# Sample attention over paged keys: key pages turned in 32x32 blocks by VectorE in place, and two loops of gate tiles regrouped beside the eight batches

## The chip, the cores and the metric

One core of one Trainium2 chip runs the whole program. The metric is device time in microseconds, as the median of several runs. A run of the same kernel in which nothing has changed can differ by a few microseconds.

## What is computed

One decoder layer for 256 prompt tokens and for 8 sample batches of 4 tokens. The part that matters here is the block attention of the sample tokens over a paged cache (8 pages of 128 keys, 8 heads of 128, four blocks of 256 keys of which each query keeps three), and the two gated projections that follow.

```python
gate = jnp.einsum('bthd,bnhd->bthn', qq.astype(jnp.float32), kbar)   # kbar: mean key of each block
gate = jnp.where(past_blk, gate, -jnp.inf)
_, top = lax.top_k(gate, topk)                                       # 3 of the 4 past blocks
...
s = (jnp.einsum('bthd,bthnkd->bthnk', qq, kg).astype(jnp.float32)
     - slopes[None, None, :, None, None] * dist.astype(jnp.float32))
s = jnp.where(ok, s, -jnp.inf)
p = jax.nn.softmax(s.reshape(B, qb, H, -1), axis=-1).reshape(s.shape)
return jnp.einsum('bthnk,bthnkd->bthd', p.astype(vg.dtype), vg).astype(q.dtype)
...
u = jax.nn.sigmoid(g_m) * (h_m @ W['w_proj_m']) + jax.nn.sigmoid(g_a) * (h_a @ W['w_proj_a'])
x = x + u @ W['w_out']
```

## The kernel before, in words

All 288 token columns are kept transposed in SBUF, and weights stream past them. Each matrix product is done to nearly float32 accuracy from two rounded halves: ScalarE copies 128 columns of weights rounded (`hi`, L690), VectorE subtracts to get the remainder (`lo`, L1131), and TensorE runs 16 x 3 products of 288 columns (`tile`, L1854: hi with both halves of x, L1867 and L1868, then the remainder, L1875). Such a tile is called a full tile; one over 8 instead of 16 row blocks (`half_tile`, L2132, lines L2138, L2139, L2142) is a half tile. Two rounded and two remainder buffers alternate, so the rounded copy of a tile waits for the last but one tile to end.

Weights land in three raw buffers of 2 MB (`load`, L456 to L459, all on SyncE's queue, in the order written). A raw buffer is free when VectorE has taken the remainders of both its halves (L1132). Buffer 0 carries gate weights during this stage; buffers 1 and 2 form a ring of four quarters for cache pages (`pages`, L498 to L504: two pages of 512 KB per quarter, over all 128 partitions). A quarter holds keys of a batch, then values of the same batch, then keys of the next batch; `kv_read` is raised by TensorE when a quarter has been read, and SyncE waits for it before the next pages.

The stage of interest has two loops. **Sample batches** (`d_batch`, TensorE L2151, ScalarE L913, VectorE L1445): for each of 8 batches TensorE runs a full memory-gate tile, the row transposes of the previous batch, then page by page 8 transposes (L1883) of 128x128 keys and 8 score products (L1879), with copies out of PSUM shared by ScalarE (L898) and VectorE (L1457); then the second gate tile, a half tile of the memory projection, the transposes of the probabilities, another half tile, and the value products (L2201, recorded as L1879). The softmax with the choice of blocks is on VectorE (L1460 to L1484) and ScalarE (L928). **Attention gates** (`ga_body`, TensorE L2211): 8 turns of two full gate tiles and two half tiles of the attention projection, each with a sigmoid on VectorE (`gate_sig`, L1426, add and reciprocal) and a sum into u (`ga_tail`, L1516). After it the output projection (`wo`) starts on the finished u.

The order within each engine is written out by hand; engines meet only through semaphores.

```python
def pages(b, r, cache, read_before):
    hold(sp, kv_read[r], read_before)
    for n in range(2):
        page = sp.value_load(ptab[0:1, ds(b * PAGES + (2 * r + n), 1)], min_val=0, max_val=N_PHYS - 1)
        sp.dma_start(ring(r)[:, n * H * DH:(n + 1) * H * DH],
                     cache[0, ds(page, 1)].rearrange("a t h d -> (a t) (h d)")).then_inc(kv_landed[r], 16)
```

Of the kernel before, what the change touches and what calls it, by code (L numbers as in the profile page):

```python
# [8 lines left out]
I32 = mybir.dt.int32  # L9
ACT = mybir.ActivationFunctionType  # L10
# [28 lines left out]
UNIT = KT * 256  # L39
CONST = dict(ident=128, cadd=384, cdist=384, sadd=32, tri=128, tris=32, lastp=128, lasts=32,  # L40
# [4 lines left out]
def constants():  # L45
# [28 lines left out]
    r = np.arange(NS)  # L74
    h, t = r // TS, r % TS
    dec = np.full((NS, PAST + OWN + NS), NEG, np.float32)
    dec[:, :PAST] = -slope[h][:, None] * (PAST + t[:, None] - np.arange(PAST)[None])
    own = np.arange(TS)[None]
    dec[:, PAST + OWN:PAST + NS] = np.where(own <= t[:, None], -slope[h][:, None] * (t[:, None] - own), NEG)
    return blob, np.tile(dec, (GROUPS, 1))  # L80
# [86 lines left out]
def build(nc, a, o):  # L167
# [9 lines left out]
    p_ga = Phase(plan, 8, [two] * 2, 4, 4, (0, 1))  # L177
# [14 lines left out]
    with ctx:  # L192
# [87 lines left out]
        top[0] += 3 * 4 * 2 * NT  # L280
        pX, pXT = put("a_P", [P, 2, 384]), put("a_PT", [P, 2, 384])
# [3 lines left out]


        dtab = put("d_table", [P, PAST + OWN + NS])
        ptab = put("d_pages", [1, NB * PAGES], I32)
        moba_end = top[0]
        top[0] = s0 + 4 * (2 * H * NS + H * P)  # L290
        KTb = [put(f"d_KT{n}", [P, 4, P]) for n in range(2)]
        qpad = put("d_qpad", [P, H * (NS + TS)])
        gs, geq, pen = put("d_gate", [P, BLOCKS]), put("d_eq", [P, BLOCKS]), put("d_pen", [P, BLOCKS])
        dmn, dmx, dsum = put("d_min", [P, 1]), put("d_max", [P, 1]), put("d_sum", [P, 1])
        dp_at = top[0]
        DP = put("d_P", [P, PAST + NS])
        KTb2 = [at(f"d_KT2{n}", [P, 4, P], dp_at + n * 4 * 4 * P) for n in range(2)]
        PT = at("d_PT", [P, PAGES, P], dp_at)
        PTown = put("d_PT_own", [NS, P])
        hrow = put("d_hrow", [P, 2 * P])  # L300
        hsd = put("d_h", [P, H, NS])
        assert top[0] <= s0 + 4 * KT * NT
        top[0] = s0 + 4 * KT * NT
        pm_w = put("w_pm_raw", [P, H * 256])
        assert top[0] <= moba_end - 4 * (PAST + OWN + NS) - 4 * NB * PAGES


        U = at("x_um", [P, KT, NT], xT_at)
# [60 lines left out]
        def sems(prefix, names):  # L369
# [24 lines left out]
        (a_s1, a_x, a_p, a_pn, a_ptr, a_ptc, a_pv, a_tmp, a_hi, a_lo, a_ktr, a_kc, a_vtr, a_vc, a_ks, a_vs, a_vcp) = sems(  # L394
            "a_", "scores x_ready p_ready p_scaled p_transposed pt_copied pv tmp_ready h_hi h_lo k_transposed k_copied "
            "v_transposed v_copied k_stored v_stored v_sample_copied")
        (d_tab, d_pg, d_q, d_tr, d_ss, d_kta, d_ktd, d_sc, d_sm, d_p, d_pn, d_ptr, d_ptc, d_pv, d_va, d_ht, d_h,
         d_hi, d_lo) = sems("d_", "table_in pages_in q_ready k_transposed scores_done k_copied_even k_copied_odd scores_of_batch "
            "exponents_ready p_ready p_scaled p_transposed pt_copied pv "
            "h_rows h_transposed h_ready h_hi h_lo")  # L400
        x_u, x_uhi, x_ulo, x_out, x_back = sems("x_", "u_ready u_hi u_lo stored loaded_again")
        kv_landed = [sem(f"pages_landed{r}") for r in range(4)]
        kv_read = [sem(f"pages_read{r}") for r in range(4)]
# [10 lines left out]
        y_ms, y_ln, y_r0, y_r = range(1, 5)  # L414
        block = ctx.enter_context(nc.Block())
# [25 lines left out]
        def pa_src(j):  # L441
            return src256(p_ga.slot(1), j)[:, 0:H]
# [6 lines left out]
        def _(sp):  # L449
# [33 lines left out]
            sp.dma_start(dtab[:], a["dec"]).then_inc(d_tab, 16)  # L483
# [14 lines left out]
            def pages(b, r, cache, read_before):  # L498

                hold(sp, kv_read[r], read_before)  # L500
                for n in range(2):
                    page = sp.value_load(ptab[0:1, ds(b * PAGES + (2 * r + n), 1)], min_val=0, max_val=N_PHYS - 1)
                    sp.dma_start(ring(r)[:, n * H * DH:(n + 1) * H * DH],
                                 cache[0, ds(page, 1)].rearrange("a t h d -> (a t) (h d)")).then_inc(kv_landed[r], 16)  # L504
# [1932 lines left out]
```

## Time and profile before

| what | us |
|---|---|
| median of three runs | 2093.78 |
| the runs | 2094.08, 2093.78, 2090.11 |
| span of the profiled execution, first to last instruction | 2090.8 |
| stage of the eight sample batches | about 512 to 810 |
| stage of the attention gates | about 810 to 964 |

The profiled execution has no other time than its span on the page; the runs are timed from outside it. Engines are named as in the profile: PE is TensorE's products, PEld its weight loads, DVE VectorE, ACT ScalarE, POOL GpSimd, SP SyncE. A float32 product of the small kind appears as two records, so "x16" of L1879 in the chain is 8 products. A busy engine in the chain of waits is what the end waited for at that moment.

### The profile page before, as it was taken

Reading aid. Unit: us, or ns where it says so; the run is one execution under the profiler, and the core shown is the slowest. Engines: PE = TensorE matmul, PEld = TensorE weight load, DVE = VectorE, ACT = ScalarE, POOL = GpSimd, SP = SyncE. Lnnn points to the kernel's source line nnn. Section 1 sums busy time; section 2 is a strip of 40 time slices with the busy share of each in tenths; the row PEclk is TensorE's granted clock in tenths of the full one; section 3 lists DMA queues with packets and bytes.
Section 4 is the critical chain, followed back from the end, with each engine's and each line's share of the span. In section 5 each row is a group of like instructions: output and inputs, shape, how many; then the busy total and the mean of one; then the engine's idle time right before and its main releaser. Section 6 shows DMA issues by size and latency. Waiting matters only on the chain.

```text
span 2090.8 us, 40528 instructions
## 1 busy us (share of the span) xinstructions
PE 2025.4 (97%) x16322; PEld 1940.8 (93%) x16322; DVE 1236.5 (59%) x1500; ACT 778.0 (37%) x951; POOL 174.4 (8%) x195
## 2 busy tenths in 40 slices
PE   6999999999999999999999989999999999999997
PEld 6988989998888889999998789999999999999997
DVE  6365456444655756666665586666644566666444
ACT  4243334344333333333443443333333333333333
POOL 4010101110000000000830050000000000000000
PEclk8999999999999999999999999999999999999998
DMA  8435636454888785656464634555455554544552
GB/s 269 149 94 161 203 112 195 137 185 163 300 296 323 283 310 196 192 179 213 144 214 155 212 121 161 163 168 169 142 168 164 190 162 160 160 160 155 167 166 100
DMA packets 305637, 384.82 MB, mean 184 GB/s; under 512 B 6162, under 2 KB 278834, under 8 KB 304770
## 3 DMA queue, kind: packets, MB, share of 16 engines
q1 hardware_dynamic: 300178, 365.62, 52.8%
q0 software_dynamic: 4896, 18.13, 2.8%
q8 instruction: 50, 0.82, 0.2%
q10 hardware_dynamic: 496, 0.11, 0.0%
q14 instruction: 17, 0.14, 0.0%
HBM read 370.96 MB, written 12.88 MB: 184 GB/s over the span
## 4 chain that ended last, share of the span: by engine, by line
PE 88%; DVE 3%; ACT 3%; DMA 2%; POOL 2%; issue 1%; ACTq 0%; DVEq 0%; SPq 0%; POOLq 0%
PE bank L1867 20%; PE bank L1868 19%; PE bank L1875 19%; PE bank L1879 6%; PE bank L1883 5%; PE bank L2378 5%; PE bank L2377 4%; PE bank L2382 4%; DMA raw<-w_in_dram 2%; ACT w_hi L690 2%; PE bank L2138 1%; PE bank L2139 1%; PE bank L2142 1%; DVE w_lo L1131 1%; POOL f_sum L653 1%
## 5 line engine op out<-in xcount | busy, mean ns | idle before, releaser
L1131 DVE TENSOR_TENSOR w_lo<-raw,w_hi 128x2048 fp32r<-128x2048 f32 (+2 forms) x289 | 608.7, 2109 | 475.6 <-ACT w_hi L690 468.5
L1867 PE MATMUL bank<-xn_hi,w_hi 128*128 128x288 f32 x3120 | 850.7, 300 | 16.4 <-DVE xn_lo L1579 5.6
L1868 PE MATMUL bank<-xn_lo,w_hi 128*128 128x288 f32 x3120 | 844.2, 297 | 0.0
L690 ACT ACTIVATE w_hi<-raw 128x2048 fp32r<-128x2048 f32 (+2 forms) x289 | 504.2, 1746 | 671.0 <-PE bank L1875 453.2
L1867 PEld LDWEIGHTS bank<-xn_hi,w_hi 128*128 128x128 f32 x3120 | 590.8, 189 | 28.4 <-issue 12.8
L1868 PEld LDWEIGHTS bank<-xn_lo,w_hi 128*128 128x128 f32 x3120 | 590.3, 189 | 0.1
L1875 PE MATMUL bank<-xn_hi,w_lo 128*128 128x288 f32 x3120 | 446.7, 296 | 2.5 <-DVE w_lo L1131 2.5
L1875 PEld LDWEIGHTS bank<-xn_hi,w_lo 128*128 128x128 f32 x3120 | 426.0, 189 | 2.7 <-DVE w_lo L1131 2.7
L2377 PE MATMUL bank<-f_hi,w_hi 128*128 128x288 f32 x704 | 191.4, 296 | 0.0
L2378 PE MATMUL bank<-f_lo,w_hi 128*128 128x288 f32 x704 | 190.9, 297 | 0.0
L2377 PEld LDWEIGHTS bank<-f_hi,w_hi 128*128 128x128 f32 x704 | 132.5, 188 | 0.1
L2378 PEld LDWEIGHTS bank<-f_lo,w_hi 128*128 128x128 f32 x704 | 132.5, 188 | 0.0
L2382 PE MATMUL bank<-f_hi,w_lo 128*128 128x288 f32 x704 | 103.1, 294 | 0.0
L2382 PEld LDWEIGHTS bank<-f_hi,w_lo 128*128 128x128 f32 x704 | 96.4, 188 | 0.0
L1741 DVE RECIPROCAL f_e<-f_e 128x288 f32<-128x288 f32 x44 | 85.9, 1953 | 1.5
L1883 PE MATMUL bank<-consts,raw 128*128 128x128 f32 x608 | 81.8, 278 | 0.9 <-DVE d_qpad L1446 0.9
L1883 PEld LDWEIGHTS bank<-consts,raw 128*128 128x128 f32 x608 | 65.6, 140 | 13.4 <-issue 12.3
L1457 DVE COPY d_KT<-bank 128x512 f32<-128x512 f32 x64 | 41.2, 686 | 53.0 <-PE bank L1883 53.0
L898 ACT ACTIVATE d_KT<-bank 128x512 f32<-128x512 f32 x64 | 34.7, 594 | 94.1 <-PE bank L1883 94.1
L1432 DVE RECIPROCAL x_gates<-x_gates 128x288 f32<-128x288 f32 (+1 forms) x24 | 61.3, 2554 | 0.8
L675 POOL DMA_DIRECT2D y_gain<-norm_final_dram x1 | 0.6, 582 | 699.3 <-PE bank L1875 699.3
L1750 DVE TENSOR_TENSOR f_a<-f_g,bank 128x288 f32<-128x288 f32 x44 | 20.0, 454 | 50.8 <-PE bank L1875 41.2
(424 smaller groups left out, 1884.8 us busy)
## 6 DMA issues: line engine op xcount, KB each, us to landing
raw<-w_in_dram SPq DMA_DIRECT2D x44, 2048.0 KB, 9.1
raw<-w_ffn_gate_dram SPq DMA_DIRECT2D x22, 2048.0 KB, 8.1
raw<-w_ffn_up_dram SPq DMA_DIRECT2D x22, 2048.0 KB, 8.0
raw<-w_ffn_down_dram SPq DMA_DIRECT2D x32, 1408.0 KB, 6.6
raw<-cache_k_dram SPq DMA_DIRECT2D x64, 512.0 KB, 4.9
raw<-cache_v_dram SPq DMA_DIRECT2D x64, 512.0 KB, 7.1
raw<-w_out_dram SPq DMA_DIRECT2D x8, 2048.0 KB, 8.5
w_pm_raw<-w_proj_m_dram SPq DMA_DIRECT2D x8, 1024.0 KB, 5.3
```

Of the source, the lines that this page charges most:

```text
L690: nc.scalar.activation(like(wh[ph.half(c)], src), src, ACT.Copy).then_inc(hi_ready, 1)
L1131: nc.vector.tensor_tensor(like(wl[ph.half(c)], src), src, like(wh[ph.half(c)], src).bitcast(F32), ALU.subtract).then_inc(slot_read[ph.slot ...
L1432: dc.run(nc.vector.reciprocal(sg[:, t:t + n, :], sg[:, t:t + n, :]))
L1741: dc.run(nc.vector.reciprocal(fe[:, t, :], fe[:, t, :]))
L1867: mm(out, wh[half][:, k, :], rh[:, k, 0:n], start=k == 0, stop=False)
L1868: mm(out, wh[half][:, k, :], rl[:, k, 0:n], start=False, stop=False)
L1875: last = mm(out, wl[half][:, k, :], rh[:, k, 0:n], start=False, stop=k == KT - 1)
L1879: return mm(out, lhsT, rhs, start=start, stop=stop)
L1883: return nc.tensor.transpose(out, src, ident[0:n, 0:n])
L2377: mm(out, wh[half][:, k, :], fah[:, kk, :], start=kk == 0, stop=False)
L2378: mm(out, wh[half][:, k, :], fal[:, kk, :], start=False, stop=False)
L2382: last = mm(out, wl[half][:, k, :], fah[:, kk, :], start=False, stop=kk == FH - 1)
```

## The change

Key pages are no longer transposed by TensorE. VectorE turns each quarter of the ring (128 partitions x 2048 columns) in place, block of 32x32 by block, four instructions per batch. For each page that leaves 32 features in the partitions of each of four groups of 32 keys; a stationary of 32 columns that holds a batch's queries once per group, on the block diagonal, gives scores with the four groups of keys in different rows. GpSimd fills these stationaries for each batch from a copy of all sample queries repeated over the four groups, which TensorE and ScalarE make once. Scores then have 256 columns instead of 1024, with four times the rows in use. The softmax works on 288 columns; the maxima and block sums of the four groups of a query are brought together by two small 32x32 turns, the row sums by a small product with a constant, and the division moves behind the value products. Value pages land with 32 keys of a page in 32 partitions and the four groups of keys along the row, so that the transposed probabilities meet them.

The order changes too. Batches 0 to 3 have two pairs of memory-gate tiles each (16 full and 16 half tiles over four batches), batches 4 to 7 two pairs of attention-gate tiles each (16 full tiles), whose sigmoids are kept in SBUF; after the batches four turns of four half tiles do the attention projection with the kept gates, their weights in buffers 1 and 2.

```diff
-    p_ga = Phase(plan, 8, [two] * 2, 4, 4, (0, 1))
+    p_gg = Phase(plan, NB, [two], 2, 2, (0,))
+    p_pa = Phase(plan, 4, [two] * 2, 4, 4, (1, 2))
...
+        qrep = put("d_q_rep", [P, H, 4, NS])
+        qown = put("d_q_own", [P, 2 * (H * NS // 2 + NS // 2)])
...
+            def k_pages(b):
+                for r in range(4):
+                    hold(sp, kv_read[r // 2], b * 2)
+                    for n in range(2):
+                        sp.dma_start(ring(r)[:, n * H * DH:(n + 1) * H * DH],
+                                     a["cache_k"][0, ds(page_of(b, r, n), 1)].rearrange("a t h d -> (a t) (h d)")).then_inc(kv_landed[r], 16)
+            def v_pages(b):
+                for r in range(4):
+                    hold(sp, kv_read[r // 2], b * 2 + 1)
+                    for n in range(2):
+                        at_ = (2 * r + n) % 4 * 32
+                        sp.dma_start(raw[1 + r // 2][at_:at_ + 32, :].rearrange("r (i c) -> r i c", i=4),
+                                     a["cache_v"][0, ds(page_of(b, r, n), 1)].rearrange("a (i r) h d -> r (a i) (h d)", i=4)).then_inc(kv_landed[r], 16)
...
+            def first_half(b, last):
+                gm_load(b * 2 + 1)
+                v_pages(b)
+                pm_load(b * 2 + 1)
+                if last:
+                    gg_load(0)
+                else:
+                    gm_load(b * 2 + 2)
+                k_pages(b + 1)
+                if not last:
+                    pm_load(b * 2 + 2)
...
+            def second_half(b, last):
+                gg_load(b * 2 + (1 - NB))
+                v_pages(b)
+                if not last:
+                    gg_load(b * 2 + (2 - NB))
+                    k_pages(b + 1)
...
+            def q_blocks(b, after):
+                hold(gp, d_step, after)
+                for i in range(4):
+                    rows_ = slice(32 * i, 32 * i + 32)
+                    nc.gpsimd.tensor_copy(W[rows_].rearrange("p (z c) -> p z c", z=2)[:, :, 0:H * 2 * NS].rearrange("p z (x s) -> p z x s", s=NS)[:, :, :, 4 * i:4 * i + 4],
+                                          qrep[rows_, :, :, ds(b * TS, TS)].rearrange("p (z m) j t -> p z (m j) t", z=2))
+                    nc.gpsimd.tensor_copy(qown[rows_].rearrange("p (z c) -> p z c", z=2)[:, :, 0:H * NS // 2].rearrange("p z (m s) -> p z m s", s=NS)[:, :, :, 0:TS],
+                                          qs[rows_, :, ds(b * TS, TS)].rearrange("p (z m) t -> p z m t", z=2)).then_inc(d_q, 1)
...
+            def second_half(b, last):
+                i0, i1 = b * 2 + -NB, b * 2 + (1 - NB)
+                gg_hi(i0, 1)
+                gg_evac(i0, 0)
+                gg_hi(i1, 0)
+                gg_evac(i0, 1)
+                exponents(b)
+                gg_hi(i1, 1)
+                p_copies(b)
+                gg_evac(i1, 0)
+                rows_out(b)
+                if last:
+                    pa_hi(0, 0)
+                else:
+                    gg_hi(b * 2 + (2 - NB), 0)
+                gg_evac(i1, 1)
...
+            def k_blocks(b, r):
+                dve.wait_ge(kv_landed[r], b * 64 + 32)
+                nc.vector.transpose(ring(r), ring(r)).then_inc(d_kt, 1)
...
+                        k_blocks(0, 0)
+                        k_blocks(0, 1)
...
+            def first_half(b, last):
+                i0, i1 = b * 2, b * 2 + 1
+                k_blocks(b, 2)
+                k_blocks(b, 3)
+                gm_lo(i0, 1)
+                gm_sig(i0, 0)
+                softmax(b)
+                pm_lo(i0, 0)
+                pm_lo(i0, 1)
+                gm_sig(i0, 1)
+                um(i0, 0)
+                gm_lo(i1, 0)
+                um(i0, 1)
+                gm_lo(i1, 1)
+                row_sums(b)
+                gm_sig(i1, 0)
+                pm_lo(i1, 0)
+                pm_lo(i1, 1)
+                gm_sig(i1, 1)
+                rows_in(b)
+                um(i1, 0)
+                if last:
+                    gg_lo(0, 0)
+                else:
+                    gm_lo(b * 2 + 2, 0)
+                um(i1, 1)
+                k_blocks(b + 1, 0)
+                k_blocks(b + 1, 1)
...
+            def second_half(b, last):
+                i0, i1 = b * 2 + -NB, b * 2 + (1 - NB)
+                k_blocks(b, 2)
+                k_blocks(b, 3)
+                gg_lo(i0, 1)
+                gg_sig(i0, 0)
+                softmax(b)
+                gg_lo(i1, 0)
+                gg_sig(i0, 1)
+                gg_lo(i1, 1)
+                row_sums(b)
+                gg_sig(i1, 0)
+                rows_in(b)
+                if last:
+                    pa_lo(0, 0)
+                else:
+                    gg_lo(b * 2 + (2 - NB), 0)
+                gg_sig(i1, 1)
+                if not last:
+                    k_blocks(b + 1, 0)
+                    k_blocks(b + 1, 1)
...
+            def scores(b):
+                pe.wait_ge(d_q, b * 4 + 4)
+                for q in range(2):
+                    pe.wait_ge(d_kt, b * 4 + (2 * q + 2))
+                    keys = raw[1 + q][:].rearrange("p (n c) -> p n c", n=4)
+                    for z in range(2):
+                        for j in range(4):
+                            for m in range(GROUPS):
+                                h = 4 * z + m
+                                last = one(B[7][m * NS:(m + 1) * NS, q * P:(q + 1) * P].rearrange("p (n r) -> p n r", n=4), W[:, (4 * h + j) * NS:(4 * h + j + 1) * NS],
+                                           keys[:, :, h * DH + 32 * j:h * DH + 32 * j + 32], start=z == 0 and j == 0, stop=z == 1 and j == 3)
+                    last.then_inc(kv_read[q], 1)
+                for z in range(2):
+                    for m in range(GROUPS):
+                        last = one(B[7][m * NS:(m + 1) * NS, SCOLS:SCOLS + NS], qown[:, (4 * z + m) * NS:(4 * z + m + 1) * NS], ks[:, 4 * z + m, :], start=z == 0, stop=z == 1)
+                last.then_inc(d_step, 1)
...
+            def p_transposes(b):
+                hold(pe, d_step, b * D_STEPS + d_p)
+                one(B[6][:, 0:1], gather, dsum[:]).then_inc(d_l, 1)
+                for q in range(2):
+                    tr(B[3][:, q * P:(q + 1) * P], DP[:, q * P:(q + 1) * P])
+                tr(B[3][0:NS, 2 * P:3 * P], DP[:, SCOLS:]).then_inc(d_ptr, 1)
...
+            def values(b):
+                pe.wait_ge(d_ptc, b + 1)
+                out = [B[4][m * NS:m * NS + 2 * TS, 0:2 * P].rearrange("r (z d) -> r z d", d=P) for m in range(GROUPS)]
+                own = Vs[:].rearrange("s (z m) d -> s m z d", m=GROUPS)
+                for q in range(2):
+                    for r in range(2):
+                        pe.wait_ge(kv_landed[2 * q + r], b * 64 + 64)
+                    val = raw[1 + q][:].rearrange("p (i z m d) -> p i m z d", i=4, z=2, d=P)
+                    for i in range(4):
+                        for m in range(GROUPS):
+                            last = one(out[m], PT[:, q, i, 2 * TS * m:2 * TS * m + 2 * TS], val[:, i, m], start=q == 0 and i == 0, stop=False)
+                    last.then_inc(kv_read[q], 1)
...
+            def attended(ph, b, i0, i1, between):
+                scores(b)
+                tile(ph, i0, 0, 1, 1)
+                between(i0)
+                tile_hi(ph, i1, 0, 0, 0)
+                p_transposes(b)
+                tile_lo(ph, i1, 0, 0, 0)
+                values(b)
+                tile_hi(ph, i1, 0, 1, 1)
+                rows_t(b)
+                tile_lo(ph, i1, 0, 1, 1)
+                between(i1)
...
+            def first_half(b, last):
+                attended(p_gm, b, b * 2, b * 2 + 1, pm_tiles)
+                if last:
+                    tile(p_gg, 0, 0, 0, 0)
+                else:
+                    tile(p_gm, b * 2 + 2, 0, 0, 0)
+            def second_half(b, last):
+                attended(p_gg, b, b * 2 + -NB, b * 2 + (1 - NB), nothing)
+                if not last:
+                    tile(p_gg, b * 2 + (2 - NB), 0, 0, 0)
...
+            def pa_body(i):
+                for j in range(4):
+                    s = p_pa.slot(j // 2)
+                    half_tile(p_pa, i, j, hah, hal, slot_read[s], p_pa.reads(i, j // 2, j % 2 + 1))
...
```

## Rows read from the trace of the kernel before

**Rows 1.** The page, part 1: busy time, share of the span, instructions.

```profile
PE 2025.4 (97%) x16322; PEld 1940.8 (93%) x16322; DVE 1236.5 (59%) x1500; ACT 778.0 (37%) x951; POOL 174.4 (8%) x195
```

**Rows 2.** Windows: one sample batch, the attention-gate loop; last clock, DMA share, GB/s.

```profile
664.00:702.00 38.00, 37.54 (x437) 32.66 (x436) 23.52 (x33) 13.43 (x20) 0.00 (x0) 1.00 0.84 305
836.00:970.00 134.00, 132.00 (x989) 131.56 (x987) 91.16 (x86) 48.11 (x46) 3.65 (x7) 1.00 0.61 192
```

**Rows 3.** Chain of waits, one sample batch: start us, us, what.

```profile
653.67 4.16 PE bank L1879 x72
...
664.41 1.96 PE bank L1883 x18
...
666.38 0.59 PE bank L1879 x16
...
677.01 0.77 PE bank L1879 x32
...
687.54 0.98 PE bank L1883 x9
...
691.74 4.16 PE bank L1879 x72
```

**Rows 4.** Chain of waits, attention gates and the output projection's start.

```profile
917.62 2.13 PE bank L1875 x16
...
936.82 2.13 PE bank L1875 x16
...
972.37 0.53 PE bank L1867
```

**Rows 5.** Groups by form, VectorE and ScalarE: busy us, mean ns, idle before.

```profile
L1131 DVE TENSOR_TENSOR w_lo<-raw,w_hi 128x2048 fp32r<-128x2048 f32 x209 | 485.0, 2324 | 282.9 <-ACT w_hi L690 275.9 <-DMA out_n_prompt_dram<-m_noutP 3.8 <-DMA xT<-x_transposed 2.4
...
L1457 DVE COPY d_KT<-bank 128x512 f32<-128x512 f32 x64 | 41.2, 686 | 53.0 <-PE bank L1883 53.0
...
L1432 DVE RECIPROCAL x_gates<-x_gates 128x288 f32<-128x288 f32 x16 | 31.3, 1954 | 0.6
...
L1739 DVE TENSOR_SCALAR f_e<-f_e 128x288 f32<-128x288 f32 x44 | 13.3, 303 | 0.0
...
L690 ACT ACTIVATE w_hi<-raw 128x2048 fp32r<-128x2048 f32 x209 | 399.1, 1911 | 502.4 <-PE bank L1875 446.0 <-PE bank L2142 20.1 <-DMA raw<-w_in_dram 13.8
```

**Rows 6.** Windows while value pages, then gate weights (two) load; GB/s last.

```profile
680.00:682.00 2.00, 2.00 (x17) 2.00 (x16) 1.93 (x7) 0.00 (x0) 0.00 (x0) 1.00 1.02 406
821.50:823.50 2.00, 2.00 (x17) 2.00 (x16) 1.63 (x1) 0.17 (x1) 0.00 (x0) 1.00 1.06 372
823.50:825.50 2.00, 2.00 (x17) 2.00 (x16) 0.71 (x1) 1.19 (x2) 0.00 (x0) 1.00 1.10 353
```

**Rows 7.** Chain of waits, a gate-weight load into an empty queue.

```profile
819.55 8.19 DMA raw<-w_in_dram
```

**Rows 8.** Windows with 32-partition transfers: x_sample's load, y_sample's last stores; GB/s last.

```profile
6.50:7.00 0.50, 0.00 (x0) 0.00 (x0) 0.00 (x0) 0.00 (x0) 0.00 (x0) 1.00 0.77 167
...
2088.90:2089.20 0.30, 0.00 (x0) 0.00 (x0) 0.00 (x0) 0.00 (x0) 0.00 (x0) 0.50 1.13 315
...
2089.20:2089.50 0.30, 0.00 (x0) 0.00 (x0) 0.00 (x0) 0.00 (x0) 0.00 (x0) 0.50 1.08 245
...
2089.50:2089.80 0.30, 0.00 (x0) 0.00 (x0) 0.00 (x0) 0.00 (x0) 0.00 (x0) 0.50 0.92 205
```

**Rows 9.** Timeline of VectorE, and chain of waits, at the first sample batch.

```profile
505.20 2.29 DVE L1131 TENSOR_TENSOR w_lo<-raw,w_hi 128x2048 fp32r<-128x2048 f32 x1
...
525.42 0.33 PE bank L1867
```

**Rows 10.** Windows around an idle stretch of TensorE; clock third from last.

```profile
1218.00:1220.00 2.00, 0.54 (x5) 0.30 (x3) 2.00 (x5) 0.67 (x2) 1.92 (x2) 1.00 0.00 0
...
1222.00:1224.00 2.00, 0.00 (x0) 0.00 (x0) 2.00 (x4) 1.98 (x2) 1.92 (x3) 0.50 0.00 0
...
1228.00:1230.00 2.00, 1.49 (x10) 1.25 (x8) 0.00 (x0) 0.00 (x0) 1.84 (x4) 0.88 0.95 302
```

More of the change, by code:

```diff
@@ L71, in constants @@
         o += w
[L74 to L77, printed above, removed]
+    row = np.arange(P)
+    m, z, i, t = row // 32, row // 16 % 2, row // 4 % 4, row % 4
+    up = slope[4 * z + m]
+    dec = np.full((P, DEC), NEG, np.float32)
+    col = np.arange(SCOLS)
+    dec[:, :SCOLS] = -up[:, None] * (PAST + t[:, None] - (128 * (col // 32) + col % 32)[None] + -32 * i[:, None])
     own = np.arange(TS)[None]
-    dec[:, PAST + OWN:PAST + NS] = np.where(own <= t[:, None], -slope[h][:, None] * (t[:, None] - own), NEG)
-    return blob, np.tile(dec, (GROUPS, 1))
+    dec[:, SCOLS + OWN:SCOLS + NS] = np.where((own <= t[:, None]) & (i[:, None] == 0), -up[:, None] * (t[:, None] - own), NEG)
+    same_row = (row[:, None] // 32 == row[None] // 32) & ((4 * z + t)[:, None] == row[None] % 8)
+    dec[:, SCOLS + OWN + NS:] = same_row
+    return blob, dec
 class Phase:
@@ L956, in _, with pa_hi @@
+            def pa_hi(i, j):
+                hi(p_pa, i, j // 2, j, pa_src(j))
+            with act.Fori(NB // 2, NB - 1) as b:
+                second_half(b, False)
+            second_half(NB - 1, True)
+            act.wait_ge(d_h, NB)
+            a_copy(hah[:, :, TP:NT], hsd[:]).then_inc(d_hi, 1)
+            for j in range(1, 4):
+                pa_hi(0, j)
+            with act.Fori(1, 4) as i:
+                for j in range(4):
+                    pa_hi(i, j)
             for q in range(4):
@@ L2098, in mo_body @@
                         tile_hi(p_gm, 0, 0, 0, 0)
+                    if not gemm and j == 3:
+                        pe.wait_ge(a_qs, 4)
+                        for n in range(4):
+                            for i_ in range(4):
+                                last = one(B[2 + n // 2][32 * i_:32 * i_ + 32, n % 2 * 256:n % 2 * 256 + 256],
+                                           ident[:, 32 * n:32 * n + 32], qs[:].rearrange("p h s -> p (h s)"))
+                        last.then_inc(d_rep, 1)
                     if not gemm and j == 4:
@@ L2206, in _ @@
-            d_batch(0, True)
-            with pe.Fori(1, NB) as b:
-                d_batch(b, False)
-            def ga_body(i, first):
-                for j in range(2):
-                    tile(p_ga, i, 0, j, j)
-                    if first and not j:
-                        rows_t(NB)
-                if first:
-                    pe.wait_ge(d_lo, 1)
-                for j in range(2):
-                    half_tile(p_ga, i, j, hah, hal, slot_read[p_ga.slot(1)], p_ga.reads(i, 1, j + 1))
@@ new lines, in nothing, with first_half @@
+            def nothing(i):
+                pass
+            def first_half(b, last):
+                attended(p_gm, b, b * 2, b * 2 + 1, pm_tiles)
+                if last:
+                    tile(p_gg, 0, 0, 0, 0)
+                else:
+                    tile(p_gm, b * 2 + 2, 0, 0, 0)
[3 more added lines that the diff above has]
+                    tile(p_gg, b * 2 + (2 - NB), 0, 0, 0)
```

486 lines of the change are left out of this document (234 added, 252 removed).

## The prediction

> **What bounds the kernel now.** I read the busy totals first, then the windows by stage, then the chain of waits through one sample batch, then the groups by shape and the DMA windows. TensorE is busy 97% of the span [rows 1]. In a stretch of one sample batch it is busy 37.5 of 38 us and in the attention-gate loop 132 of 134 us [rows 2], so in both the order of work on TensorE sets the time. One batch takes 691.74 - 653.67 = 38.07 us from one value product to the next; one turn of the attention-gate loop takes 936.82 - 917.62 = 19.2 us (two full tiles of 6.4 us and two half-depth tiles of 3.2 us) [rows 3, 4]. A batch holds the same 19.2 us of projection tiles, so 18.9 us of it is page attention. Seen in the chain [rows 3]: 64 page transposes at 1.02 us per 8 (8.2 us; the 18 in the row are 16 of these and two of a result), scores at 0.57 to 0.59 us per page (4.6 us, with the sample's own keys 4.9), 9 probability transposes 0.98 us, the value products 4.16 us, and about 1 us of waits.
>
> **What the change removes on TensorE.** The 8.2 us of page transposes go to VectorE. Of the 9 probability transposes 3 stay, and one tiny product is added (0.5 us for all). The score products keep their count and their 128 columns, the value products theirs; strided keys and narrower stationaries I charge at nothing, since the same small products in this order cost 36 ns each now [rows 3]. Attention per batch on TensorE is then 4.9 + 0.5 + 4.2 + 0.2 = 9.8 us. A first-half batch carries four full and four half tiles, 38.4 + 9.8 = 48.2 us; a second-half batch four full tiles, 25.6 + 9.8 = 35.4 us; the last loop 16 half tiles, 51.2 us. TensorE alone: 4 x 48.2 + 4 x 35.4 + 51.2 = 385.6 us against 8 x 38.07 + 8 x 19.2 = 458.2 us now. The gain on offer is 73 us; the question is what waits take its place.
>
> **What it adds on VectorE.** Four turns of 128x2048 per batch. No turn is in this trace; the nearest row is a 2048-column float32 pass, 2.3 us (w_lo), and the copy that leaves PSUM, 686 ns per 512 columns, would scale to 2.7 us [rows 5]. I take 2.3 us, the row of the same shape in SBUF; the 2.7 us are the upper end, and the lower is 2.1 us, a 288-column pass in SBUF of 303 ns scaled [rows 5]. That is 9.2 us per batch, against eight 0.69 us copies (5.5 us) that go, with as many on ScalarE. The softmax works on 288 instead of 1056 columns but in more, smaller steps: about 5 us either way, beside a full tile. In a second-half batch VectorE then has four weight remainders (9.2), four gates (add 0.3 and reciprocal 1.95, 9.0 us [rows 5]), the turns and the softmax: 32.4 us against TensorE's 35.4. No room is left for waits. GpSimd's eight small copies per batch come while the next tiles run and have tens of us; if they took as long as the gap to the next scores, the scores would wait.
>
> **What it moves on the queue.** Per batch SyncE's queue now carries, in a second-half batch, gate weights (2 MB), value pages (4 MB), gate weights, key pages (4 MB). Keys and values of a batch share the same two buffers, so this is a cycle: scores free the buffers, values land, value products free them, keys land, VectorE turns them, scores. The prices: 2 MB of weights run at 353 to 372 GB/s, 5.9 us of data, 8.2 us from issue to landing when the queue is empty, which I split as 1.4 us before the data and 0.7 us behind it [rows 6, 7]. Pages over all 128 partitions run at 406 GB/s, so 4.19 MB take 10.3 us [rows 6].
>
> The value pages change shape: each 512 KB page goes into 32 partitions, two pages into the same half of the partitions, then two into the other. The trace has two such shapes: the last stores of y_sample (32 partitions) run at 245 and 205 GB/s when nothing else is left, and while the 32-row x_sample loads, the rate is 167 GB/s in the window shown, some of it a small constant load [rows 8]. I take 225 GB/s, the mean of those two store windows, 18.6 us per batch. The ends are 406 GB/s (10.3 us), as the whole-width pages run now, and 200 GB/s (21 us), just under the lower store. The Trainium skill, in "SBUF — State Buffer", section "Door 1: The DMA port swizzle", speaks against this change: partitions 0 to 63 reach only 8 of the 16 DMA ports, and its table ends at about 218 GB/s for 0 to 31 or 0 to 63. By that the load would be an estimated 19.2 us and the sum some 5 us higher; the store windows agree with it.
>
> **A second-half batch, from the end of its scores.** The next gate load is issued as VectorE finishes the remainder behind the last turn, at about 0: data until 7.4. Values follow in the ring: until 26.0, landed 26.7. TensorE has done its tile at 6.4, waits for the gate weights (8.2 + 1.9 for the rounded copy on ScalarE, [rows 5], = 10.2), and waits in the middle of the value products from 19.1 to 26.7. Second half of the products 2.2 (28.9), the next tile with its row transposes 6.6 (35.5). The following gate load runs 26.0 to 31.9, landed 32.6, rounded 34.5, remainder 36.8; VectorE then does the gate (39.1) and four turns (48.3); the second half of the scores 2.7: **51.0 us** (floor 35.4). Keys are on the ring until 42.2 and are not last.
>
> **A first-half batch.** Values land at 26.7 as well; TensorE, with half tiles in between, would want the second pair of buffers at 21.7. Then 2.2 (28.9), tile 6.6 (35.5), two half tiles 6.4 (41.9). At 0.5 us into the next tile VectorE starts four turns (9.2), and 2.7 us of scores follow: 41.9 + 0.5 + 9.2 + 2.7 = **54.3 us** (49.3 without the wait for values).
>
> **Sum.** The first scores end at 525.4 now [rows 9]. After: the remainder that starts at 505.2 ends at 507.5 [rows 9], two turns 4.6, the prompt head's three passes and waits some 2.5, two turns 4.6, scores 2.7: 522. Then 4 x 54.3 + 3 x 51.0 = 370.2; the last batch 28.9 + 6.6 and 3.1 for a gate that stands in front of the last sample columns: 38.6; 51.2 of half tiles; 6.8 of tails: 988.8. Now the output projection's last columns start at 972.4 [rows 4]. That is 16 us slower. Idle TensorE also loses its clock: it stands from 1218.5 to about 1224, the granted clock is 0.50 (1.2 GHz) by 1222 and back in the window from 1228 [rows 10]: about 5 us of work at half speed, 2.5 us lost. My value waits are 5 us (first half) and 7.6 us (second half); eight such losses are 20 us, part of it beside VectorE's chain, and shorter gaps in the trace lose none, so I charge 8. The sum is +24 us. The profiled span is 2090.8 us and the median of the runs 2093.8, so 3 us lie around it; on the median, **2118 us**.
>
> **Rivals.** (1) *Value pages run at full width's rate.* For it: 406 GB/s is what the queue gives pages now [rows 6]; against it: the 32-partition rows [rows 8]. Values then land at 18.3, the products end at 21.3, the second-half chain is gate load to 24.3, remainder 28.5, gate 30.8, turns 40.0, scores 42.7; a first-half batch is 49.3. 522 + 4 x 49.3 + 3 x 42.7 + 31.0 + 58.0 = 936.3: 36 us faster, **2058**. The sign turns where the value load takes about 16 us, that is 260 GB/s. (2) *In between*, 280 GB/s (15.0 us), the mean of the first two store windows [rows 8]: 3.6 us less in each of 8 batches than 18.6 and no clock loss, 16 - 29 = -13, **2081**. (3) *Turns are slow*: if a turn takes two passes, 4.6 us, each of 8 batches and the start gain 9.2 us on VectorE's chain: some **2192**. The Trainium skill, "VectorE: DVE Perf Modes", section "The three transpose paths", gives 311 ns for a 128x128 turn of 16-bit data; sixteen of these would be an estimated 5.0 us, fixed cost counted sixteen times, and no run here shows it yet. (4) *Nothing waits*, the change does what its tile count says: -73 and -3 at the start, **2018**; against it, single buffers and VectorE at 32.4 of 35.4 us.
>
> **How the numbers follow.** Forecast 0.62, (1) 0.20, (2) 0.10, (3) 0.06, (4) 0.02. The likeliest case alone spans 2100 to 2140: 200 GB/s adds 19, the full clock loss 12, turns at 2.1 us take off some 6. Cases of both signs matter, so the range runs from rival (1) with a little room, 2054, to the forecast with 200 GB/s and part of the clock loss, 2146. A measurement of this kernel tells 0.2%, 4 us, from no change. Faster: (1), (2), (4) and a sliver of the forecast, 0.34; same 0.05; slower 0.61.
>
> **What would show it.** Right: value pages with over 9 us to landing and DMA windows near 220 GB/s while they load; TensorE idle inside the value products, released by a DMA; batch periods near 54 and 51 us; turns of 2.3 us; half clock after the waits; TensorE's transposes down by 560. Wrong: value pages at 400 GB/s, a second-half period of 43 us or less, or turns well off 2.3 us.

## The result, and the profile after

The changed kernel takes 2155.34 us (median of four runs, 2152.78 to 2158.37) against 2092.58 us for the kernel before (median of four here, of three in the table above): ratio 1.029, 95% interval 1.028 to 1.031, so 62.8 us slower. The profiled execution took 2154.47 us, its span 2152.8. The forecast was 24 us slower: the sign was right, the size was not, and 2155 lies 9 us above the range.

The page of the changed kernel, part 1, to be held against [rows 1]; then the two groups of part 5 and the two DMA issues of part 6 on which the prediction rested.

```profile
PE 1989.0 (92%) x15810; PEld 1901.4 (88%) x15810; DVE 1249.3 (58%) x1500; ACT 736.8 (34%) x889; POOL 189.6 (9%) x261
...
L2041 PE MATMUL bank<-raw,d_PT 128*8 128x256 f32 x512 | 44.1, 504 | 58.8 <-DMA raw<-cache_v_dram 58.8
...
L1499 DVE STREAM_TRANSPOSE raw<-raw 128x2048 f32<-128x2048 f32 x32 | 71.2, 2279 | 0.7 <-DVE d_stat L1658 0.2
...
raw<-cache_k_dram SPq DMA_DIRECT2D x64, 512.0 KB, 7.7
raw<-cache_v_dram SPq DMA_DIRECT2D x64, 512.0 KB, 14.2
```

The value products before, of the same part:

```profile
L1879 PE MATMUL bank<-raw,d_PT 128*32 128x256 f32 x512 | 29.3, 381 | 0.0
```

TensorE went from 97% to 92% of a longer span. A turn takes 2.28 us, as forecast. The value products stood 58.8 us in all, always for value pages, which now need 14.2 us from issue to landing (7.1 before). The value products themselves also became slower: 504 ns each, with the same 256 columns, against 381 ns before; what slowed them is the granted clock, as e4 shows.

What TensorE waits for during the batches (engine, line, waited for: us in total, times, longest):

```profile
PE bank L2041 <- DMA raw<-cache_v_dram: 58.8, 11, 7.9
PE bank L2041 <- DVE raw L1499: 24.9, 11, 4.1
PE bank L2029 <- ACT w_hi L754: 17.1, 5, 6.1
```

The chain of waits, first an early batch from its last turn to the next batch's value products, then the value products of the other batches (start us, us, what). In [rows 3] the same chain was TensorE, but for about 1 us behind the copies out of PSUM.

```profile
514.89 2.27 DVE raw L1499
517.16 2.19 DVE w_lo L1226
519.57 0.38 SPq L473
...
521.00 1.00 SPq L529
...
529.96 18.88 DMA raw<-cache_v_dram
548.97 4.57 PE bank L2041 x40
553.54 0.54 PE bank L2029
...
560.02 2.14 PE bank L2037 x16
...
565.12 1.96 DVE x_gates L1527
...
572.52 2.99 DVE raw L1499 x2
575.51 1.40 issue
576.91 2.27 DVE raw L1499
579.17 2.18 DVE w_lo L1226
...
610.39 4.57 PE bank L2041 x40
...
671.69 4.57 PE bank L2041 x40
...
794.54 4.57 PE bank L2041 x40
...
819.97 2.19 DVE w_lo L1226
...
832.84 17.44 DMA raw<-cache_v_dram
850.41 4.41 PE bank L2041 x40
...
904.43 4.57 PE bank L2041 x40
...
963.22 4.33 PE bank L2041 x40
```

Read it as a ring. The last turn ends at 579.17, the remainder behind it frees the gate buffer at 581.35, the gate load and eight value pages follow on SyncE's queue, TensorE stands until the values have landed, and only after its products and tiles does VectorE come to the next turns. The batch in between (value products at 735.05) is left out of the rows. From one wait to the next it is 61.4, 61.3, 63.4 and 59.5 us in the four early batches (forecast 54.3) and 55.9, 54.0 and 58.8 us in the late ones (forecast 51.0).

Windows of the changed kernel over that value load and the products behind it (window, length, busy us of PE, PEld, DVE, ACT, POOL; last three: granted clock, DMA share, GB/s):

```profile
530.00:532.00 2.00, 2.00 (x17) 2.00 (x16) 1.90 (x2) 1.52 (x1) 0.00 (x0) 1.00 1.00 203
...
536.00:538.00 2.00, 2.00 (x18) 2.00 (x17) 1.93 (x1) 0.00 (x0) 0.00 (x0) 1.00 1.04 229
...
544.00:546.00 2.00, 0.00 (x0) 0.00 (x0) 0.00 (x0) 0.00 (x0) 0.00 (x0) 1.00 0.99 200
546.00:548.00 2.00, 0.00 (x0) 0.00 (x0) 0.00 (x0) 0.00 (x0) 0.00 (x0) 0.84 1.06 277
...
552.00:554.00 2.00, 2.00 (x18) 0.65 (x11) 1.23 (x1) 1.05 (x2) 0.00 (x0) 0.50 1.10 351
...
556.00:558.00 2.00, 2.00 (x11) 2.00 (x11) 0.00 (x0) 0.00 (x0) 0.00 (x0) 0.60 1.03 399
558.00:560.00 2.00, 2.00 (x18) 2.00 (x17) 0.00 (x0) 0.00 (x0) 0.00 (x0) 1.00 1.03 412
```

The value pages move at 200 to 229 GB/s (mean 214 over the 1 us windows of all eight loads in which values alone move), with the DMA engines shown as fully busy; key pages, over all partitions, reach 412 in the last row. TensorE stands from 542.4; the granted clock is 0.50 (1.2 of 2.4 GHz) when it works again and stays there through the products and nearly half of the time of the next tile, to about 557.6.

**The account.** From 500 us to the start of the output projection (972.4 before, 1036.8 after), the windows of 1 us add up to this; "half clock" is the busy time of each window times what the granted clock lacks to 1.

| us | before | after | difference |
|---|---|---|---|
| TensorE's work, at full clock | 461.3 | 387.8 | -73.5 |
| lost to half clock | 0.0 | 40.6 | +40.6 |
| idle | 11.1 | 108.4 | +97.3 |

So the gain on offer, 73 us by the prediction, was taken in full (to some 2 us: the same remainder on VectorE starts at 505.20 before and at 503.40 after, so the two accounts do not begin at quite the same work), and 138 us of idle and slow TensorE took its place. Of the half clock, 27 us lie behind the waits for values, 1.7 to 4.4 us in each of the eight batches.

### The profile page after: what moved, and what is told of

It is laid out like the page before. It is cut to its first block, busy times and chain, and to the rows that moved or that the text cites. A ratio compares the mean times of both kernels' runs of the same rounds, so it can differ in the third digit from the quotient of the medians.

```text
span 2152.8 us, 39415 instructions
## 1 busy us (share of the span) xinstructions
PE 1989.0 (92%) x15810; PEld 1901.4 (88%) x15810; DVE 1249.3 (58%) x1500; ACT 736.8 (34%) x889; POOL 189.6 (9%) x261
## 4 chain that ended last, share of the span: by engine, by line
PE 73%; DMA 9%; DVE 7%; issue 3%; SPq 3%; ACT 3%; POOL 1%; ACTq 0%; DVEq 0%; POOLq 0%
PE bank L2029 17%; PE bank L2030 16%; PE bank L2037 16%; DMA raw<-cache_v_dram 7%; PE bank L2041 5%; PE bank L2562 4%; PE bank L2561 4%; PE bank L2566 4%; DVE raw L1499 2%; DVE w_lo L1226 2%; PE bank L2045 2%; SPq L515 1%; SPq L529 1%; DMA raw<-w_in_dram 1%; ACT w_hi L754 1%
## 5 line engine op out<-in xcount | busy, mean ns | idle before, releaser
L2029 PE MATMUL bank<-xn_hi,w_hi 128*128 128x288 f32 x3120 | 861.3, 304 | 32.1 <-ACT w_hi L754 17.9
L2030 PE MATMUL bank<-xn_lo,w_hi 128*128 128x288 f32 x3120 | 853.1, 299 | 0.0
L2029 PEld LDWEIGHTS bank<-xn_hi,w_hi 128*128 128x128 f32 x3120 | 599.4, 192 | 47.6 <-ACT w_hi L754 22.6
L2030 PEld LDWEIGHTS bank<-xn_lo,w_hi 128*128 128x128 f32 x3120 | 598.3, 192 | 0.1
L2041 PE MATMUL bank<-raw,d_PT 128*8 128x256 f32 x512 | 44.1, 504 | 58.8 <-DMA raw<-cache_v_dram 58.8
L2041 PEld LDWEIGHTS bank<-raw,d_PT 128*8 128x8 f32 x512 | 15.5, 107 | 81.6 <-issue 76.6
L1499 DVE STREAM_TRANSPOSE raw<-raw 128x2048 f32<-128x2048 f32 x32 | 71.2, 2279 | 0.7 <-DVE d_stat L1658 0.2
L1549 DVE TENSOR_TENSOR w_lo<-w_pm_raw,w_hi 128x1024 fp32r<-128x1024 f32 x16 | 19.6, 1225 | 78.6 <-ACT w_hi L969 78.4
L2041 PE MATMUL bank<-raw,d_q_blocks 128*32 128x128 f32 x1024 | 36.2, 301 | 26.2 <-DVE raw L1499 24.9
L2041 PEld LDWEIGHTS bank<-raw,d_q_blocks 128*32 128x32 f32 x1024 | 31.1, 121 | 30.4 <-DVE raw L1499 26.6
## 6 DMA issues: line engine op xcount, KB each, us to landing
raw<-cache_v_dram SPq DMA_DIRECT2D x64, 512.0 KB, 14.2
```

The lines of the kernel that those rows point to most:

```text
L1499: nc.vector.transpose(ring(r), ring(r)).then_inc(d_kt, 1)
L2029: mm(out, wh[half][:, k, :], rh[:, k, 0:n], start=k == 0, stop=False)
L2030: mm(out, wh[half][:, k, :], rl[:, k, 0:n], start=False, stop=False)
L2041: return mm(out, lhsT, rhs, start=start, stop=stop)
```

## The experiments

e1 to e4 and e6 are edits of the changed kernel, made singly; e5 and e7 build on e1.

**e1: value pages over all partitions.** The products still meet the right keys, because the exponentials are written in the new order.

```diff
-                        at_ = (2 * r + n) % 4 * 32
-                        sp.dma_start(raw[1 + r // 2][at_:at_ + 32, :].rearrange("r (i c) -> r i c", i=4),
+                        at_ = (2 * r + n) % 4
+                        sp.dma_start(raw[1 + r // 2][at_:P:4, :].rearrange("r (i c) -> r i c", i=4),
...
-                one(B[6][:, 0:1], gather, dsum[:]).then_inc(d_l, 1)
+                one(B[6][:, 0:1], gather, dsum[:], stop=False)
+                one(B[6][:, 0:1], gather, dmn[:], start=False).then_inc(d_l, 1)
...
-                    tr(B[3][:, q * P:(q + 1) * P], DP[:, q * P:(q + 1) * P])
+                    tr(B[3][:, q * P:(q + 1) * P], hrow[:, q * P:(q + 1) * P])
...
-                nc.scalar.activation(DP[:], DP[:], ACT.Exp, bias=dmx[:], accum_out=dsum[:]).then_inc(d_step, 1)
+                nc.scalar.activation(hrow[:].rearrange("p (q r n) -> p q n r", q=2, n=4), DP[:, 0:SCOLS].rearrange("p (q n r) -> p q n r", q=2, n=4),
+                                     ACT.Exp, bias=dmx[:], accum_out=dsum[:])
+                nc.scalar.activation(DP[:, SCOLS:], DP[:, SCOLS:], ACT.Exp, bias=dmx[:], accum_out=dmn[:]).then_inc(d_step, 1)
```

> Value page n of a buffer goes to partitions n, n+4, n+8, ... instead of 32 neighbouring ones; the exponentials are written in that order, so that the transposed probabilities still meet their values (one more small ScalarE pass and one more tiny product per batch). Theory A, the partitions reached set the rate of the value pages: DMA windows of 380 GB/s or more while they load, under 9 us to landing, waits inside the value products under 15 us in all (58.8 in the changed kernel), hardly any half clock behind them, and about 2058 us, between 2040 and 2080. Rival B, the queue's order and SyncE's 1.2 us per page hold the values back: the last page is still issued some 10 us behind the gate load, and the time stays above 2120. Rival C, the cut of a page into 4 KB pieces sets the rate: windows stay near 212 GB/s and the time within 6 us of 2155.

2076.05 us; ratio to the kernel before 0.992 (0.989 to 0.995), so 79 us less than the changed kernel and now a little faster than the kernel before. A window of e1 over the value pages, its DMA issues, and TensorE's longest waits:

```profile
530.00:532.00 2.00, 2.00 (x17) 2.00 (x17) 0.00 (x0) 0.64 (x2) 0.00 (x0) 1.00 1.03 410
```

```profile
raw<-cache_v_dram SPq DMA_DIRECT2D x64, 512.0 KB, 7.4
```

```profile
PE bank L2043 <- DVE raw L1501: 25.5, 11, 4.0
PE bank L2031 <- ACT w_hi L754: 13.8, 5, 4.5
```

Theory A holds: the same bytes, in the same 4 KB pieces, on the same queue in the same order, move at 410 GB/s instead of 214. B and C fall. The waits for values shrink from 58.8 to 0.4 us and the half clock from 40.6 to 16.9. What is left is waits for turns and for rounded gate weights.

**e2: the two halves in alternation.** Same shape of page, another order.

```diff
-                        at_ = (2 * r + n) % 4 * 32
+                        page = 2 * (r // 2) * 2 + (r % 2 + 2 * n)
+                        at_ = page % 4 * 32
...
-                                     a["cache_v"][0, ds(page_of(b, r, n), 1)].rearrange("a (i r) h d -> r (a i) (h d)", i=4)).then_inc(kv_landed[r], 16)
+                                     a["cache_v"][0, ds(page_of(b, 0, page), 1)].rearrange("a (i r) h d -> r (a i) (h d)", i=4)).then_inc(kv_landed[r], 16)
```

> Value pages keep their 32 neighbouring partitions, but are issued in the order 0, 64, 32, 96 instead of 0, 32, 64, 96. If pages follow one another on the queue with little in flight at once, as the Trainium skill, SBUF - State Buffer, section Can I just issue two DMAs to hit both halves, has it, the windows stay at 205 to 230 GB/s and the time within 6 us of 2155. If two neighbouring pages are in flight together and fill both halves of the ports, the windows go to 300 GB/s or more and the time to 2060 to 2100.

2147.65 us, ratio 1.027 (1.025 to 1.029). A window of e2 in a value load:

```profile
534.00:536.00 2.00, 2.00 (x17) 2.00 (x17) 1.90 (x3) 1.20 (x1) 0.00 (x0) 1.00 1.04 225
```

The seven windows of 2 us from 534 to 548 have 213 to 229 GB/s, 223 in the mean, about 4% over the changed kernel, and the time falls by 8 us, a little more than the 6 that were expected at most. Pages for the two halves that follow one another on this queue do not reach the rate of e1. The Trainium skill, "SBUF — State Buffer", section "Can I just issue two DMAs to hit both halves?", says two such transfers gain only 6% together over a single one; these windows, with 4%, agree that the gain is small.

**e3: the remainder ahead of the last turns.**

```diff
-                k_blocks(b, 2)
-                k_blocks(b, 3)
                 gm_lo(i0, 1)
+                k_blocks(b, 2)
+                k_blocks(b, 3)
```

(the same with `gg_lo` in the late batches)

> VectorE takes the remainder that frees the gate buffer ahead of the last two turns of a batch instead of behind them; nothing else moves. Theory A': the gate load of 2 MB stands in front of the values on the queue, and 5.6 us of its time leave the chain in each of 8 batches; waits inside the value products fall from 58.8 to under 30 us, part of the half clock goes with them: 2085 to 2115. Rival: the scores come 2.2 us later in each batch and the time of the values is their own rate alone: 2140 to 2170.

2108.74 us, ratio 1.007 (1.004 to 1.010): 46.6 us less than the changed kernel, where 8 x 5.6 = 45 had been worked out. TensorE's waits in e3:

```profile
PE bank L2041 <- DVE raw L1499: 42.9, 11, 6.7
PE bank L2041 <- DMA raw<-cache_v_dram: 18.6, 4, 5.4
```

The wait for values fell by 40 us, the wait for turns rose by 18, the wait for rounded gate weights fell from 17.1 to 0.8 and the half clock from 40.6 to 32.2; together that is 47 us, so the agreement with 45 is a balance of several terms and not the 5.6 us alone. The gate load in front of the values on one queue was a full member of the ring; its place there is decided on VectorE, by one instruction of 2.2 us.

**e4: a fill for the wait.**

```diff
                 for q in range(2):
+                    for k in range(36 if q else 0):
+                        mm(B[2][:, 0:NT], xh[:, k % KT, 0:P], xh[:, k % KT, 0:NT], start=True, stop=True)
                     for r in range(2):
                         pe.wait_ge(kv_landed[2 * q + r], b * 64 + 64)
```

> Between the two halves of the value products TensorE runs 36 products of 128x288 of the input columns, 4.8 us, whose result nobody reads; the last wait for values is 6.6 us in the first batch of the changed kernel. Theory: the half clock behind that wait (value products 3.6 instead of 1.9 us for half of them, the tile behind them 8.6 instead of 6.5) lies on the chain that sets the end, some 4 us in each batch where the wait is long, and goes away: 2118 to 2135. Rival, what the forecast did: most of the loss lies beside VectorE's chain: 2147 to 2165, or later still if the fill itself delays the products where the wait is under 4.8 us (eight times 4.8 us would be 2193).

2133.80 us, ratio 1.019 (1.016 to 1.021): 21.5 us less, for about 40 us of added work that computes nothing (36 of these products take 5.0 us in its chain, eight times over). The chain of e4 at the first value products, and a window in its wait:

```profile
534.33 18.48 DMA raw<-cache_v_dram
552.95 2.46 PE bank L2041 x40
```

```profile
552.00:554.00 2.00, 1.05 (x20) 0.61 (x24) 0.00 (x0) 0.00 (x0) 0.00 (x0) 1.00 1.11 351
```

The value load is as slow as ever (18.48 us), but the granted clock is still 1.00 when the values land, and the same 40 records take 2.46 instead of 4.57 us. Half clock falls from 40.6 to 17.1 us in the account. So the clock behind the value waits was on the path, worth 21 us.

**e6: a quarter of each turn.**

```diff
-                nc.vector.transpose(ring(r), ring(r)).then_inc(d_kt, 1)
+                nc.vector.transpose(ring(r)[:, 0:512], ring(r)[:, 0:512]).then_inc(d_kt, 1)
```

> The changed kernel, but each turn covers only the first 512 of its 2048 columns; three quarters of the keys stay unturned in the scores. A turn should take about 0.6 us instead of 2.28, so VectorE has 6.7 us less per batch. Theory: in this kernel turns, gate load, values, value products and tile stand behind one another in one cycle per batch, so most of the 6.7 us leave the time in each of 8 batches, up to the point where TensorE's own tile in front of the scores ends last (some 2 to 4 us earlier than the turns): 2100 to 2135. Rival, the turns lie beside TensorE's tiles and only the value load counts: 2147 to 2160.

```profile
L1499 DVE STREAM_TRANSPOSE raw<-raw 128x512 f32<-128x512 f32 x32 | 20.1, 681 | 0.7 <-DVE d_stat L1658 0.2
```

That group is e6's; the turn took 681 ns, not 0.6 us. 2099.41 us, 56 us less; VectorE was relieved of (71.2 - 20.1) = 51.1 us. The time is a little below the expected range, which had TensorE's own tile in front of the scores take over: TensorE no longer waits for turns at all (24.9 us in the changed kernel), yet the time falls by as much as the whole relief, in part because the remainder behind the turns, which starts the gate load, comes earlier. So in the changed kernel the turns are on the path. The gain is not all theirs, though: TensorE's waits for values fell by 12.8 us, those for rounded weights by 5.3 and the half clock by 15.6 beside the 24.9 of waits for turns, and what the turns alone would give at an unchanged clock was not tried. Still, even with three quarters of the turning left out it is no faster than the kernel before.

**e5 and e7: towards a better kernel.** Both keep e1's value pages. e5 moves turns and remainders on VectorE (the tail of an early batch, then of a late one):

```diff
-                gm_sig(i1, 1)
                 rows_in(b)
                 um(i1, 0)
...
+                for r in range(4):
+                    k_blocks(b + 1, r)
+                gm_sig(i1, 1)
                 um(i1, 1)
...
-                gg_sig(i1, 1)
                 if not last:
                     k_blocks(b + 1, 0)
                     k_blocks(b + 1, 1)
+                    gg_lo(b * 2 + (2 - NB), 1)
+                    k_blocks(b + 1, 2)
+                    k_blocks(b + 1, 3)
+                gg_sig(i1, 1)
```

> The strided value pages of the first experiment, and VectorE's order changed: in batches 0 to 3 all four turns of the next batch come ahead of the last gate's sigmoid and its product into u; in batches 4 to 7 the remainder that frees the gate buffer comes between the second and third turn and the last sigmoid behind the turns. Theory: with the values at full rate the turns (25.5 us of waits in TensorE's scores) and, in the later batches, the gate load of 8.1 us behind the last remainder set the pace; 2.7 us less in front of the scores of each early batch, 4 to 6 us less in each late one and some of the 16.9 us of half clock: 2035 to 2055. Rival: key pages land only just before their turns, so that earlier turns wait for them, and the order gives nothing: 2068 to 2082.

2066.51 us, ratio 0.987 (0.985 to 0.989): 9.5 us less than e1, short of the expected 21 to 41. The late batches went from 45 and 46.3 us to 40.5 (the chain has scores at 771.6, 812.0 and 852.5); the early ones stayed at 51.9, because the sigmoid that was moved now delayed the remainders of the memory projection behind it (TensorE's waits of e5):

```profile
PE bank L2045 <- DVE raw L1501: 21.7, 8, 4.0
...
PE bank L2315 <- DVE w_lo L1551: 4.0, 3, 1.4
```

e7 mends that:

```diff
                 gm_lo(i0, 1)
+                pm_lo(i0, 0)
                 gm_sig(i0, 0)
                 softmax(b)
-                pm_lo(i0, 0)
                 pm_lo(i0, 1)
...
                 pm_lo(i1, 0)
+                k_blocks(b + 1, 0)
+                k_blocks(b + 1, 1)
                 pm_lo(i1, 1)
...
-                for r in range(4):
-                    k_blocks(b + 1, r)
+                k_blocks(b + 1, 2)
+                k_blocks(b + 1, 3)
```

> The kernel of e5 with VectorE's order in batches 0 to 3 changed once more: the first two turns of the next batch's keys stand between the two remainders of the memory projection, where VectorE waited 8.1 us for ScalarE, and the first of these remainders of the next pair stands ahead of the softmax. Theory: in the early batches VectorE's own order was the bound (51.9 us a batch in e1 and e5, TensorE's floor 48.2); TensorE's wait for the turns goes from about 3.6 to under 1 us there and the wait for the projection's remainder goes too: 2.5 to 3.5 us in each of four batches, 2052 to 2060. Rival: the keys of the first quarter land later than the middle of that idle stretch, the turns then hold up the second remainder and the half tile behind it, and the time stays at 2064 to 2075.

2054.16 us, ratio 0.981 (0.979 to 0.982): 39 us faster than the kernel before and 101 us faster than the changed one. Part 1 of its page and its longest wait of TensorE: TensorE is back at 96%, and of the waits for turns four are left, 14 us in all. From value products to value products its early batches take 47.6 to 49.8 us, where the prediction counted 48.2 us of TensorE's work, and its late ones 41 us, where it counted 35.4: what is left to gain lies there.

```profile
PE 1972.1 (96%) x15826; PEld 1900.9 (92%) x15826; DVE 1250.1 (61%) x1500; ACT 740.7 (36%) x905; POOL 193.2 (9%) x261
```

```profile
PE bank L2047 <- DVE raw L1501: 14.1, 4, 3.8
```

## Why the prediction was right in sign and short in size

**What held.** TensorE's saving (73 forecast, 73.5 in the account); the turn (2.3 against 2.28 us); the ring of waits in the early batches and its order; 560 transposes fewer on TensorE; the value pages as the part that decides, with the first value wait ending at 548.9 where 522 + 26.7 = 548.7 was forecast (by two errors that cancel there: it began 2.7 us earlier, most of that because this execution reached the stage 1.8 us earlier, and took 2.8 us longer). GpSimd's fills of the stationaries end none of TensorE's waits in the list, and strided keys charged at nothing show no price: the work at full clock fell by what was forecast. Rival (1) is e1: its mechanism is right (values at 410 GB/s, the sign turns), its time was too good by 18 us, since its batches are 51.8 and 45 to 46 us, not 49.3 and 42.7. Rival (3), slow turns, is out at 2.28 us.

**What failed.** The forecast put the output projection's start 16 us late plus 8 for the clock, 24; it is 64 us late. By the account, 33 of the 40 us between are half clock (40.6 where 8 was charged) and 8 are idle time (97 where 16 + 73 = 89 was forecast), less 1 us of work. Taken apart by steps:

- *"Shorter gaps in the trace lose none, so I charge 8."* This is the main error, and the reading of the trace behind it was wrong. In the kernel before, TensorE stood 2.6 us ahead of the very columns of the output projection with which the sum is compared, and ran at half clock behind it, from 972.5 to about 975.6, just behind the end of the account above:

```profile
971.00:972.00 1.00, 0.00 (x0) 0.00 (x0) 1.00 (x2) 0.84 (x1) 0.00 (x0) 1.00 1.08 451
...
973.00:974.00 1.00, 1.00 (x6) 1.00 (x6) 0.00 (x0) 0.00 (x0) 0.00 (x0) 0.50 0.81 321
```

Other waits of that trace, 2.5 us up to 372.6 and 3.05 us up to 1130.7, lost none, so a short wait was open to either. Every batch of the changed kernel pays: in the early batch shown, the second half of the value products takes 4.57 us (2.46 at full clock in e4) where 2.2 was charged and the tile behind it 8.6 (553.54 to 562.2) where 6.6 was. That is 4.4 us in this batch, on the path, not beside VectorE's chain, because VectorE's next work waits for just these tiles. The eight losses of 2.5 us that the prediction worked out and then discounted would have been nearer, but still low: the account has 27 us behind the value waits, of which e4 gave back 21.5, and 40.6 us of half clock in all; the rest lies elsewhere in the batches, where the forecast gave no clock loss.
- *"Values follow in the ring: until 26.0, landed 26.7."* From the end of the remainder they landed at 29.5 us in the early batch shown (519.35 to 548.84) and at 28.1 in the late one shown. In the early batch that is three parts of about 1 us, estimated from windows of 1 us: the rate is 215 GB/s, not 225, so 4.19 MB take 19.5 us, not 18.6 (the ends, 200 and 406, held it); the gate load ahead of them ended 0.8 us later than the 7.4 assumed; and the landing came some 1.8 us behind the data, not 0.7. Of the two figures for the page load the estimate of 19.2 us by the Trainium skill, "SBUF — State Buffer", section "Door 1: The DMA port swizzle", was the nearer one; e1 bears its rule out, since spreading the partitions alone took the rate from 214 to 410 GB/s.
- *"The following gate load runs 26.0 to 31.9, landed 32.6, rounded 34.5, remainder 36.8."* In a late batch this is not what the turns wait for. In the one whose values land at 794.5 the weights are rounded at 802.2, as forecast, but VectorE's copy of rows out of TensorE's tile stands ahead of their remainder in its order, and this tile, slowed by the clock, gives the rows only at 805.9 and ends at 807.9; the gate behind it ends at 810.9, 16.4 us after the landing where 12.4 was forecast. So here too the tile at half clock is on the path.
- Together in an early batch: 54.3 + 4.4 for the clock + 2.8 for the landing + 1.2 between tile and turns - 0.8 for turns and remainder = 61.9, against 61.3 to 63.4 measured in the first three. The seven periods exceed the forecast by 28.4 and 15.7 us, the tail behind the last values (963.22 to 1036.8) by 3.7; less the 8 us already charged, that is the 40 us.

The range missed for the same reason. Its upper end took the slow rate and part of a clock loss of 20 us; with that loss in full it would have been 2118 + 19 + 12 = 2149, still 6 us short of the measured time, because the loss itself was 40.6 us and not 20.

## What to carry to other kernels

When keys and values share buffers with one another and a queue with weights, write the ring of waits down and ask of each member what would shorten it: here one instruction's place on VectorE was worth 47 us, and the partitions that a page lands in 79 us. A transfer into 32 neighbouring partitions ran at half the rate of one into 32 partitions spread four apart, so a layout that needs "32 keys per page" can often be had at full rate by permuting the columns that meet it. Before charging a wait on the path with its own time alone, list every stretch that the trace shows at half clock, with what stood ahead of it; where a wait could bring one, carry the slower work behind it in full in the upper end of the range.

## What was not expected of the hardware

The granted clock does not follow the length of a wait alone. Windows around one wait for turns, of the changed kernel and of e1:

```profile
576.00:578.00 2.00, 0.84 (x32) 0.57 (x24) 2.00 (x2) 0.35 (x1) 0.00 (x0) 1.00 0.00 0
578.00:580.00 2.00, 0.77 (x28) 0.77 (x32) 2.00 (x2) 0.00 (x0) 0.00 (x0) 1.00 0.00 0
580.00:582.00 2.00, 2.00 (x65) 1.96 (x58) 1.90 (x3) 0.00 (x0) 0.41 (x2) 1.00 0.00 0
```

```profile
570.00:572.00 2.00, 0.42 (x16) 0.15 (x8) 2.00 (x2) 0.00 (x0) 0.00 (x0) 1.00 0.00 0
572.00:574.00 2.00, 1.16 (x36) 1.16 (x40) 2.00 (x2) 0.00 (x0) 0.00 (x0) 0.89 0.00 0
574.00:576.00 2.00, 2.00 (x53) 1.93 (x45) 1.90 (x3) 0.00 (x0) 0.00 (x0) 0.50 0.00 0
```

In both, TensorE stood 2.4 us between the two halves of the scores; in the changed kernel the clock stayed at 1.00, in e1 it fell to 0.50. What makes the difference was not tried. The kernel before has such pairs too: half clock behind a wait of 2.6 us at 972.4, none behind 3.05 us at 1130.7, and half clock from 129.0 to 132.7 behind 6 us of small products in whose windows TensorE is shown as busy throughout. In e4, with its fill, at most 2.8 us of standing were left before the value products, and in seven of eight batches these ran at full clock (2.46 us; 4.08 in the other).

Two lengths of the turn were measured, 681 ns for 512 columns and 2279 for 2048. A straight line through them, an estimate, has 1.04 ns a column and some 150 ns fixed; the long one comes to 142 ns for each 128x128 of float32. The Trainium skill, "VectorE: DVE Perf Modes", section "The three transpose paths", has 311 ns for such a block of 16-bit data; by that a turn would be an estimated 5.0 us, and these runs show less than half of it.
